# Gated delta rule on one core: earlier norms, a last convolution in two parts, one gate product moved, inversion groups of 3, 4 and 3 chunks

### What is the reference?

```python
def short_conv(x, w):                       # three taps along the tokens
    ...
    return jax.nn.silu(sum(xp[:, i:i + L] * w[i] for i in range(CONV_K)))

def gdn_inputs(qkv, ab, conv_w, a_log, dt_bias):
    q, k, v = jnp.split(short_conv(qkv, conv_w), [GDN_QK, 2 * GDN_QK], axis=-1)
    q = l2_normalize(q.reshape(...)) * GDN_DK ** -0.5
    k = l2_normalize(k.reshape(...))
    ...

def gdn_chunked(q, k, v, g, beta, s0, need_out):      # chunks of 128 tokens
    a_mat = jnp.eye(CHUNK, dtype=f32) + bc[..., None] * jnp.einsum('nbhid,nbhjd->nbhij', kc, kc) * dec_strict
    sol = lax.linalg.triangular_solve(a_mat, rhs, left_side=True, lower=True, unit_diagonal=True)
    ...
        def step(s, xs):                    # the sweep over the chunks
            u = ub_n - jnp.einsum('bhcd,bhde->bhce', w_n, s)
            o = jnp.einsum('bhcd,bhde->bhce', qd_n, s) + jnp.einsum('bhij,bhje->bhie', aqk_n, u)
            return gl_n * s + jnp.einsum('bhcd,bhce->bhde', kd_n, u), o
    ...

def gdn_output(o, gate, gdn_norm_g):
    y = rms_norm(o, gdn_norm_g) * jax.nn.silu(gate.reshape(B, L, GDN_HEADS, GDN_DV))
```

### What was edited?

- Projection: the squares, sums and roots of norms 9 to 19 come at earlier ranges (two at some ranges), and the normalising products on VectorE follow them. The last block's convolution, Silu and transposes are made in two parts, split at token 767. The transposes use other PSUM banks. The first of the 8 gate products is computed here, half before and half after the last block's transposes.
- Delta rule stage: 7 gate products are left in the first part. The first six units follow one gate matmul each, the others 1.5 each. The inversion groups have 3, 4 and 3 chunks (before 4, 4, 2). VectorE begins group 0's columns at unit 10 (before 14); of group 1's 30 columns it makes 6 before the gates end, 14 before the sweep, and 10 in step 0 of the sweep. GpSimd makes 10, 8, 6 and 6 columns of group 2 in steps 0 to 3 (before 6 in each of steps 0 to 4). Half of the loads of group 0's inverses are issued by ScalarE.

```diff
     # stage_gdn_project
-    turn_bank = lambda u: 4 + u % 2 if u < VU - 4 else (6, 7, 0, 1)[u - VU + 4]
+    turn_bank = lambda u: 4 + u % 2 if u < VU - 4 else u - VU + 4
+    square_at = [9 + i if i < 9 else 9 + i - (i - 7) // 3 if i < 16 else 6 + i for i in range(len(norms))]
...
+    due = lambda at: [i for i in range(len(norms)) if square_at[i] == at]
+    rooted = lambda at: sum(a + 2 <= at for a in square_at)
+    HALF = LC + 511
...
         # TensorE
-                if 0 <= i - 10 < len(norms):
-                    squares_sum(i - 10)
+                for j in due(i - 1):
+                    squares_sum(j)
...
+            def first_gate(lo, hi):
+                for k in range(lo, hi):
+                    nc.tensor.matmul(e.ps[:, 6, :], w[:, 0, k, 0:P], e.hT[:, k, LC:LC + 512], start=(k == 0), stop=(k == KD - 1))
+
             v_tokens(NB - 2, 0, 3)
+            loaded(6)
+            pe.wait_ge(s_ln, len(norms))
+            first_gate(0, 4)
             v_tokens(NB - 1, 0, 3)
+            first_gate(4, KD)
...
         # ScalarE
-                nc.scalar.activation(d, d, ACT.Silu).then_inc(s_silu, 1)
+                if m < NB - 1:
+                    nc.scalar.activation(d, d, ACT.Silu).then_inc(s_silu, 1)
+                    return
+                nc.scalar.activation(d[:, 0:HALF], d[:, 0:HALF], ACT.Silu).then_inc(s_silu, 1)
+                act.wait_ge(s_conv, m + 2)
+                nc.scalar.activation(d[:, HALF:], d[:, HALF:], ACT.Silu).then_inc(s_silu, 1)
...
-                if 0 <= i - 9 < len(norms):
-                    square(i - 9)
-                if 0 <= i - 11 < len(norms):
-                    root(i - 11)
-                if r == 2 and m >= 1:
+                for j in due(i - 2):
+                    root(j)
+                for j in due(i):
+                    square(j)
+                if m >= 1 and r == (1 if m == NB - 1 else 2):
                     silu(m - 1)
...
         # VectorE
+                cuts = [[(a, 0, (LC, L)[a]) for a in parts]]
+                if last:
+                    cuts = [[(0, 0, LC), (1, 0, 511)], [(1, 511, L)]]
...
-                    for i in range(raw_of(m - 5) if m > 4 else 0, raw_of(m - 4)):
+                    for i in range(rooted(raw_of(m - 1) - 1) if m > 4 else 0, rooted(raw_of(m) - 1)):
                         normalise(i)

     # stage_gdn
-    groups = ((0, 4), (4, 8), (8, TA))
+    groups = ((0, 3), (3, 7), (7, TA))
+    product_due = [n if n < 6 else (3 * n) // 2 - 3 for n in range(2 * TA)]
-    FIRST = 14
+    FIRST = 10
...
         # GpSimd
-                if s < 5:
-                    third_columns(6 * s, 6 * s + 6)
+                if s < 4:
+                    third_columns((0, 10, 18, 24)[s], (10, 18, 24, 30)[s])
...
         # TensorE
+            for g in range(1, 2 * GH):
+                h, r = g // 2, g % 2
...
+                    if n < 2 * TA and KD * (g - 1) + k >= product_due[n]:
+                        keys_keys(n)
+                        n += 1
...
         # ScalarE
+            gate_out(0)
...
+            for g in range(3, 2 * GH):
                 gate_out(g)
+                if g == 2 * GH - 2:
+                    act.wait_ge(zeroed, 1)
+                    act.wait_ge(inv_st[0], 32)
+                    for b in range(4):
+                        act.dma_start(diagonal(0, 1, b), straight(0, 1, b)).then_inc(inv_ld[0], 16)
+                        act.dma_start(xt_blocks(0, 1, b), turn(0, 1, b)).then_inc(inv_ld[0], 16)
...
         # VectorE
-            inverse_columns(0, 2 * (2 * TA - FIRST), 18)
-            turn(2)
-            inverse_columns(0, 18, 30)
+            turn_blocks(2)
+            inverse_columns(0, 2 * (2 * TA - FIRST), 30)
             inverse_end(0)
             inverse_begin(1)
-            inverse_columns(1, 0, 10)
-            dve.wait_ge(gate_mm, 2 * GH)
+            inverse_columns(1, 0, 6)
+            dve.wait_ge(gate_mm, 2 * GH - 1)
...
-            inverse_columns(1, 10, 30)
-            inverse_end(1)
+            inverse_columns(1, 6, 20)
             for s in range(TA):
...
-                if s == 5:
+                if s == 0:
+                    inverse_columns(1, 20, 25)
+                elif s == 4:
                     dve.wait_ge(third, 61)
                     inverse_end(2)
...
+                if s == 0:
+                    inverse_columns(1, 25, 30)
+                    inverse_end(1)
```

More of the change, by code:

```diff
@@ L651, in stage_gdn_project @@
     VU = 3 * GH
-    turn_bank = lambda u: 4 + u % 2 if u < VU - 4 else (6, 7, 0, 1)[u - VU + 4]
+    turn_bank = lambda u: 4 + u % 2 if u < VU - 4 else u - VU + 4
+    square_at = [9 + i if i < 9 else 9 + i - (i - 7) // 3 if i < 16 else 6 + i for i in range(len(norms))]
+    assert all(b >= a for a, b in zip(square_at, square_at[1:]))
+    assert all(square_at[i] > (2 * m + 3 if m < GH else raw_of(m) + 2) for i, (m, r) in enumerate(norms))
+    due = lambda at: [i for i in range(len(norms)) if square_at[i] == at]
+    rooted = lambda at: sum(a + 2 <= at for a in square_at)
     base = lambda m: LC if m < GH else 0
+    HALF = LC + 511
     with nc.Block() as block:
@@ L682, in v_tokens @@
             def v_tokens(m, lo, hi):
-                pe.wait_ge(s_silu, m + 1)
                 h = m - 2 * GH
                 for g in range(lo, hi):
+                    pe.wait_ge(s_silu, m + 2 if m == NB - 1 and g >= 1 else m + 1)
                     u = 3 * h + g
@@ L690, in v_tokens @@
                         pe.wait_ge(s_tok, u - 1)
-                    elif u >= VU - 2:
-                        pe.wait_ge(s_raw, NQ)
                     elif u >= VU - 4:
-                        pe.wait_ge(s_ln, len(norms))
+                        pe.wait_ge(s_raw, NQ - VU + 1 + u)
                     for j in range(4 * g, min(4 * g + 4, TA)):
@@ L881, in _ @@
                     v_out(m - 2)
-                dve.wait_ge(s_raw, raw_of(m))
+                last = m == NB - 1
+                dve.wait_ge(s_raw, raw_of(m) - last)
                 for t in range(max(2 * m - 1, 0), min(2 * m + 1, TL)):
@@ L889, in _ @@
                 parts = range(2) if m >= GH else range(1, 2)
[L890 to L902, removed]
+                cuts = [[(a, 0, (LC, L)[a]) for a in parts]]
+                if last:
+                    cuts = [[(0, 0, LC), (1, 0, 511)], [(1, 511, L)]]
+                for n, cut in enumerate(cuts):
+                    if n == 1:
+                        dve.wait_ge(s_raw, raw_of(m))
+                    for a, lo, hi in cut:
+                        taps += 1
+                        nc.vector.tensor_scalar(D2[a][:, lo:hi], V(m % 2, 0)[a][:, lo:hi], cw[:, 0, m:m + 1], None, ALU.mult).then_inc(s_taps, 1)
+                    dve.wait_ge(s_taps, taps)
+                    for a, lo, hi in cut:
+                        taps += 1
+                        nc.vector.scalar_tensor_tensor(out=D2[a][:, lo:hi], in0=V(m % 2, 1)[a][:, lo:hi], scalar=cw[:, 1, m:m + 1], in1=D2[a][:, lo:hi],
+                                                       op0=ALU.mult, op1=ALU.add).then_inc(s_taps, 1)
+                    dve.wait_ge(s_taps, taps)
+                    for a, lo, hi in cut:
+                        ins = nc.vector.scalar_tensor_tensor(out=D2[a][:, lo:hi], in0=V(m % 2, 2)[a][:, lo:hi], scalar=cw[:, 2, m:m + 1], in1=D2[a][:, lo:hi],
+                                                             op0=ALU.mult, op1=ALU.add)
+                    ins.then_inc(s_conv, 1)
                 if m == 4:
@@ L927, in stage_gdn @@
     ptmp = A.take("f_ptmp", 256)
-    XTA = A.take("f_xta", 2, 4, GH, 64)
+    XTA = A.take("f_xta", 2, 3, GH, 64)
     go = A.take("f_go", 2, 512)
@@ L931, in stage_gdn @@
     A.give("hT", "w_gdn")
-    XTB = A.take("f_xtb", 2, TA - 4, GH, 64, high=True)
+    XTB = A.take("f_xtb", 2, TA - 3, GH, 64, high=True)
     BK.append(A.take("f_bk1", 32, 32, high=True))
@@ L942, in stage_gdn @@
     Gs, Ts, Bi, Kd, Eg, _ = (e.g_small[:, i] for i in range(6))
-    groups = ((0, 4), (4, 8), (8, TA))
+    groups = ((0, 3), (3, 7), (7, TA))
+    group_of = [g for g, (lo, hi) in enumerate(groups) for _ in range(lo, hi)]
+    product_due = [n if n < 6 else (3 * n) // 2 - 3 for n in range(2 * TA)]
     e.w_o = A.tensor[:, A.words - KD * D:A.words].rearrange("p (k n) -> p k n", n=D)
     e.s_wo = e.keep_sem("or_wo")
-    FIRST = 14
+    FIRST = 10
     rows_d = e.rows_d
@@ L949, in stage_gdn @@
     blk_d, inv_d, invt_d = (nc.dram_tensor(f"gd_{n}", (3, P, 1024), F32).ap() for n in ("blk", "inv", "invt"))
-    xt = lambda d, k: XTA[:, d, k] if k < 4 else XTB[:, d, k - 4]
+    xt = lambda d, k: XTA[:, d, k] if k < 3 else XTB[:, d, k - 3]
     col = lambda v: v.unsqueeze(2).broadcast_to([P, GH, P])
@@ L979, in stage_gdn, with rows_of, diagonal, xt_blocks @@
     eg_slot = lambda s, d: 2 * (s % 2) + d
+    def rows_of(g, d, b):
+        lo, hi = groups[g]
+        n = GH * (hi - lo)
+        return slice((2 * b + d) * n, (2 * b + d + 1) * n)
```

(63 more changed lines are left out.)

### Where does the old version spend its time?

The page is one execution under the profiler, slowest core; times in us unless marked ns, Lnnn a source line. Parts: engine busy times, 40 slices in busy tenths (PEclk is TensorE's granted clock), DMA queues, the critical chain, the costliest instruction groups (busy, mean ns, idle before and its releaser), DMA issues. The chain is left out here.

```text
span 3681.8 us, 32940 instructions
## 1 busy us (share of the span) xinstructions
PE 3437.5 (93%) x12628; PEld 1788.6 (49%) x12628; DVE 1530.7 (42%) x2841; ACT 748.2 (20%) x1454; POOL 560.1 (15%) x437
## 2 busy tenths in 40 slices
PE   6999999987996799999978999899999999999999
PEld 3446655546943344444434664355444444444444
DVE  3727853665445100000008568999223312221510
ACT  2005632433521000000002223233301101001000
POOL 0003420025700000000000020144200222221000
PEclk8999999988997899999998999999999999999999
DMA  6400000034344688888843032122223011110400
GB/s 243 166 10 24 1 13 23 24 103 111 92 149 177 243 316 321 316 315 317 318 148 146 0 68 89 55 66 69 103 69 109 29 46 46 46 42 22 154 23 35
DMA packets 199730, 427.52 MB, mean 116 GB/s; under 512 B 71465, under 2 KB 125897, under 8 KB 186769
## 3 DMA queue, kind: packets, MB, share of 16 engines
q1 hardware_dynamic: 190162, 394.11, 30.9%
q0 software_dynamic: 8272, 29.38, 2.6%
q10 hardware_dynamic: 1152, 2.10, 0.2%
HBM read 380.50 MB, written 43.88 MB: 115 GB/s over the span
## 5 line engine op out<-in xcount | busy, mean ns | idle before, releaser
L1863 PE MATMUL psum<-arena 128*128 128x512 f32 x1536 | 669.0, 593 | 2.7 <-DVE arena L1946 1.3
L3276 PE MATMUL psum<-arena 128*128 128x512 f32 x1232 | 533.8, 596 | 4.3 <-DVE arena L3334 3.4
L1863 PEld LDWEIGHTS psum<-arena 128*128 128x128 f32 x1536 | 288.8, 190 | 360.2 <-issue 357.1
L3276 PEld LDWEIGHTS psum<-arena 128*128 128x128 f32 x1232 | 235.5, 191 | 302.2 <-issue 296.7
L3430 PE MATMUL psum<-arena 128*128 128x512 f32 x528 | 226.9, 592 | 3.6 <-PEq L3249 3.6
L741 PE MATMUL psum<-arena 128*128 128x512 f32 (+1 forms) x512 | 198.3, 540 | 1.1 <-PEq L451 1.1
L2901 PE MATMUL psum<-arena 128*128 128x512 f32 x416 | 191.1, 602 | 3.7 <-ACT arena L2963 3.3
L2407 DVE TENSOR_SCALAR_CACHE_REDUCE arena<-arena 128x1024 f32<-128x1024 f32 (+2 forms) x192 | 173.6, 942 | 2.6 <-PEq L2480 0.8
L3430 PEld LDWEIGHTS psum<-arena 128*128 128x128 f32 x528 | 99.7, 189 | 130.9 <-issue 130.6
L2990 POOL TENSOR_SCALAR arena<-arena 128x128 f32<-128x128 f32 (+7 forms) x64 | 112.9, 1776 | 327.9 <-DVE arena L3026 327.9
L2151 PE MATMUL psum<-arena 128*128 128x512 f32 (+1 forms) x384 | 161.2, 580 | 0.0
(11 more groups left out here) (515 smaller groups left out, 4629.6 us busy)
## 6 DMA issues: line engine op xcount, KB each, us to landing
arena<-in_w_gate_dram SPq DMA_DIRECT2D x32, 2048.0 KB, 7.5
arena<-in_w_up_dram SPq DMA_DIRECT2D x32, 2048.0 KB, 9.1
arena<-in_w_down_dram SPq DMA_DIRECT2D x32, 2048.0 KB, 8.2
arena<-in_w_mod_dram SPq DMA_DIRECT2D x12, 2048.0 KB, 9.5
arena<-gd_rows SPq DMA_DIRECT2D x56, 256.0 KB, 3.9
arena<-in_w_in_dram SPq DMA_DIRECT2D x22, 512.0 KB, 4.7
arena<-in_w_ffn_gate_dram SPq DMA_DIRECT2D x11, 1024.0 KB, 5.3
arena<-in_w_ffn_up_dram SPq DMA_DIRECT2D x11, 1024.0 KB, 5.3
```

The source lines that it names most:

```text
L1863: ins = nc.tensor.matmul(ps[:, banks + j, :], lhs[:, k], W[n][:, h, k % 4, j * 512:(j + 1) * 512], start=(k == 0), stop=(k == KD - 1))
L3276: ins = nc.tensor.matmul(out(q), left[:, k], right[:, k], start=first and k == 0, stop=last and k == 3, skip_group_check=not first)
```

### What were the times without the change?

| what | value |
| --- | --- |
| median of 3 runs | 3687.49 us |
| the profiled execution: its time, its span | 3683.62 us, 3681.8 us |
| granted TensorE clock, mean | 0.966 |
| busy share: PE, DVE, ACT, POOL | 93%, 42%, 20%, 15% |
| projection stage: last matmul of its line L741 ends | 748.1 us |
| delta rule stage: first matmul of its line L1212 | 766.75 us |

### Did it help?

New time over old: 1.005, so close to no change.

The changed kernel takes 3708.79 us (median of 5, 3700.60 to 3709.71) against 3688.17 us of the kernel before in the same comparison (median of 5): a ratio of 1.005, 95% interval 1.0038 to 1.0061. It is 20.6 us slower, outside the predicted range and on the other side.

A forecast was written before the change was run, and what follows sets the result against it. Three waits were taken to set the time: VectorE's norms ending the projection, VectorE before the sweep's first update, GpSimd's columns in the sweep. Gains of 26 us against about 12 lost gave 14 to 17 net: 3672 us, range 3655 to 3685.

The forecast's parts named there:

- About 12 us of TensorE idle: Projection: at six ranges sums wait for ScalarE's copy and root, 1.6 us, plus 1.28 us table loads at two; a loss.
- rival to the other side: Projection: ScalarE waits for VectorE's normalising behind a convolution; over 30 us lost, 3695 us; no chance of its own.
- slower: Whole kernel: the outcome of a slower changed kernel, from any cause, given a chance of 0.06.
- The stage ends at about 758 us: Projection's end: three norms, about 10 us of VectorE, leave the tail; first gate product fills TensorE's gaps; 9 us gained.
- The gate product gone from the next stage, 7 us: Delta rule stage: the first gate product, 16 matmul passes, is no longer made there; 7 us gained.
- Ten fewer columns before the first update, 5 us: Before the sweep's first update: VectorE has ten fewer columns to make; about 5 us gained.
- 4.5 us less of GpSimd's columns: Sweep: GpSimd makes four more columns in its 11.76 us pause, so the paced part has 4.5 us less.
- GpSimd's columns as the pace of the sweep: Sweep from 880.28 us: GpSimd has no pause for about five steps, so its column work sets the pace.
- loads the prediction held hidden: Sweep: the later loads of group 1 are hidden behind GpSimd, with no cost counted.
- the other three terms: Delta rule stage: gate product gone 7 us, ten fewer VectorE columns about 5 us, GpSimd's columns 4.5 us, all gains.

### Why was the prediction wrong?

The main cause of the slowdown is the earlier schedule of the norms in the projection. With that schedule alone undone, the kernel took 3690.37 us, 18.4 us less than the changed kernel's 3708.79; with it alone added to the kernel before, 3704.94 us, 17.6 us more. A second part costs as well: with VectorE's inversion columns also begun at unit 14 again (a unit is one of the 20 key-by-key products of the delta rule stage), the kernel took 3679.43 us, a further 10.9 us less. What is left of the change gains 8.4 us against the kernel before (3687.87 us beside it). These are differences along one chain of runs, so that they add up proves nothing; that the norms cost the same from both ends does. With each run taken against the kernel before beside it, the two parts are 17.6 and 11.5 us.

The prediction's terms, and what the two profiled executions show for each (us, minus is a gain; the four terms that gain add to 25.5, which the prediction has as 26):

| term | forecast | read |
| --- | --- | --- |
| TensorE's waits in the projection: its last matmul | +12 | +20.8 |
| norms out of the tail: last projection matmul to first gate matmul | -9 | -7.6 (18.6 to 11.0) |
| one gate product gone: first to last gate matmul | -7 | -1.2 (80.8 to 79.6) |
| fewer columns, GpSimd's work moved: gates' end to the last state scaling | -9.5 | +0.3 (149.0 to 149.2) |
| sum | -13.5 | +12.3 |

- **"About 12 us of TensorE idle" in the projection.** This is the step behind the main cause. The mechanism was seen, that a sum of squares now waits for a root which ScalarE makes only after copying out the range just finished. The size was not: TensorE waited 16.9 us in seven places, most of all 6.04 and 5.08 us almost in a row. In the 24 us around those two the mean granted clock was 0.72, and the last matmul came 20.8 us later. By the prediction's own terms the early norms cost 3 us net, 12 lost and 9 gained; measured, 17.6 to 18.4. The four root buffers, which the prediction had as its rival to the other side, did act: ScalarE stood for 9.05 us until VectorE freed one, behind a convolution that itself waited for the latest range. With eight buffers the last matmul came 9.2 us sooner. The prediction held that this would cost over 30 us if it came, and gave "slower", from whatever cause, 6 chances in 100; a fifth norm falling on one block, with four buffers, could be counted in the code.
- **"The stage ends at about 758 us", 9 us gained.** The tail did shrink, by 7.6 us and with the first gate product (7.2 us) inside. But it hangs on the last matmul, so the stage ended at 779.9, 13.2 us later than before.
- **The gate product gone from the next stage, 7 us.** It was gone, but the 20 units took 58.8 us where they had taken 52.4. The prediction left the units' own loop out of the sum: a row buffer is loaded again only after VectorE's product four units back, and two columns now followed each product from unit 10 on, in front of the next one. Both runs had the norms late: with the columns from unit 10 the units took 58.9 us, from unit 14 on 51.8, and the gates ended 9.3 us sooner.
- **Ten fewer columns before the first update, 5 us, and 4.5 us less of GpSimd's columns.** Each came in its place and was lost again behind it. From the end of the gates to the sweep's first update 25.0 us became 20.2. But the ten columns went into step 0 of the sweep, the last five beside GpSimd's scaling and masking, where an operation on 128x108 elements took 1.22 us against 0.27 outside. From step 0's update to step 1's, 11.2 us became 21.1, and TensorE waited 9.33 us for it. The changed kernel, VectorE (L1420 and L1421 the columns, L1460 step 1's update), GpSimd beside it and TensorE behind it, with one column outside first:

```profile
851.98 0.27 DVE L1420 TENSOR_TENSOR arena<-arena 128x108 f32<-128x108 f32 x1
...
890.14 1.02 DVE L1420 TENSOR_TENSOR arena<-arena 128x130 f32<-128x130 f32 x1
891.19 1.24 DVE L1421 TENSOR_TENSOR arena<-arena 128x130 f32<-128x130 f32 x1
892.47 1.22 DVE L1420 TENSOR_TENSOR arena<-arena 128x108 f32<-128x108 f32 x1
...
900.82 1.28 DVE L1460 TENSOR_TENSOR arena<-arena,psum 128x512 f32<-128x512 f32 x2
```

```profile
892.24 1.32 POOL L1142 TENSOR_TENSOR arena<-arena 128x512 f32<-128x512 f32 x1
```

```profile
901.65 3.75 PE L1273 MATMUL psum<-arena 128*128 128x128 f32 x16 [9.33 <-DVE arena L1460]
```

- **GpSimd's columns as the pace of the sweep.** They were the pace only while they lasted. From GpSimd's scaling of step 1 to that of step 5, 66.7 us became 63.4: a gain of 3.3 where 4.5 were forecast, although eight columns instead of six stretched step 1 to 21.6 us (17.2 before). From step 5 to step 9, 49.5 us became 57.6. The row loads of step 4 wait for step 2's output, and so for step 1's late update; TensorE waited a further 1.48 us in between for group 1's inverses, whose loads the prediction held hidden. They went out 31.1 us after step 0's update before the change (first row, the kernel before) and 44.0 us after it (second row, the changed kernel):

```profile
903.54 0.34 SPq L995 DMA_DIRECT2D arena<-gd_rows  x1
```

```profile
923.74 0.34 SPq L1042 DMA_DIRECT2D arena<-gd_rows  x1
```

  From there they follow every 14.5 us to the sweep's end, and GpSimd is out of rows from step 5 on, where it was from step 7 on before. GpSimd of the changed kernel in step 5:

```profile
951.15 2.04 POOL L1166 TENSOR_TENSOR arena<-arena 128x512 f32<-128x512 f32 x2
956.38 1.27 POOL L1142 TENSOR_TENSOR arena<-arena 128x512 f32<-128x512 f32 x1 [3.19 <-DMA arena<-gd_rows]
```

  So the step that the prediction put at nothing is what ten columns in step 0 do to the row loads of later steps. This is read from the traces and the order of waits in the code; no run isolated it.
- **The rest does gain, but less than forecast.** Without the two losing parts the change is 0.2% faster, 8.4 us. The 9 us of the tail are not in that run, since its norms are late again; the other three terms were to bring 16.5.

The profiled executions account for 16.9 of the 20.6 us, and for 12.3 up to the sweep's end; the changed kernel's is the fastest of its five. The 4.6 us behind it are spread over stages that do the same work. Four of the five executions of the changed kernel had a mean granted clock of 0.963 or 0.964, the profiled one 0.965, and 19 of the kernel before 0.964 to 0.968; that fits, but no run tells whether the change causes it.

### What carries over to other kernels?

Moving work off one engine's tail into the stretch where another engine is the bound is worth only what the bound engine does not wait for: for each step moved earlier, write down in which step of the bound engine its result is asked for, and count the buffers of the ring (here the four root buffers) at the step where most items fall. An engine that is idle half the time can still be inside a ring's loop; work put in front of the operation that frees a buffer delays every later load. When several parts of one change are measured together, try them one at a time: here one constant (the unit at which VectorE's columns begin) and one list (the ranges of the norms) held 29 us of losses that hid a gain of 8.

### What did the runs show of the hardware?

- After a pause of 6.04 us TensorE's next pair of matmuls took 2.07 us, and after the 5.08 us that followed, 2.05, where a pair takes 1.02. The granted clock was 0.50 there, the lower of its two levels, 1.2 against 2.4 GHz. With eight root buffers the pair behind a pause of 3.17 us took 2.04 us, also at 0.50. Behind the pauses of 0.29 us a pair took 1.10 us, and behind those of 1.36 and 2.57 us a pair of 128x256 took 0.67 us, where it takes 0.60.
- A switch from Silu to the root costs ScalarE a table load of 1.28 us, here between TensorE and its sum (rows below, the changed kernel): the load began 0.02 us after the copy ended, the root 0.01 us after the load, and TensorE waited 2.57 us in all. The Trainium skill, "ScalarE: Activation LUTs", section "What ACT_TABLE_LOAD costs", states about 1283 ns for the load and about 1380 ns more of draining; this trace agrees on the first number and shows no separate time for the second.

```profile
673.91 0.38 ACT L813 ACTIVATE arena<-psum 128x256 f32<-128x256 f32 x1 [2.44 <-PE psum L745]
674.31 1.28 ACT L800 ACT_TABLE_LOAD   x1
675.60 0.69 ACT L800 ACTIVATE arena<-psum,arena 128x512 f32<-128x512 f32 x1
```

- VectorE's additions and products of two SBUF operands, 128x108 and 128x130, took 1.02 to 1.24 us beside GpSimd's of 128x512 (1.28 to 1.32 us each), and 0.27 to 0.30 us alone. The Trainium skill, "GPSIMD Engine Reference", section "Specifications", says that GpSimd shares its SBUF interfaces with VectorE and contends with instructions that have two SBUF inputs; the trace agrees, with three to four times the duration.
